# A two-layer hybrid trunk in split fp32: softmax scaling on ScalarE, another pace of the conv taps, roots by a power, 512-column feed-forward products, and a gather in halves

**Profile.** One profiled execution on the slowest core, in us unless ns is written; L12 is line 12 of the kernel. 1 busy time (PEld: TensorE's weight loads), 2 busy tenths in 40 slices (PEclk: granted clock), 3 DMA queues, 4 the chain that ended last, 5 costly groups with the idle time before them and its releaser, 6 DMA issues.

```text
span 1671.2 us, 27896 instructions
## 1 busy us (share of the span) xinstructions
PE 1636.0 (98%) x9226; PEld 1427.1 (85%) x9226; DVE 1399.1 (84%) x1687; ACT 1161.0 (69%) x1455; POOL 178.3 (11%) x161
## 2 busy tenths in 40 slices
PE   8899999999998999999999999999999999999996
PEld 8889999999898999788888888888888888888885
DVE  7998766555689976698999999998989998999997
ACT  5676544444466754388888887888888888888884
POOL 1534000000033421000000000000000000000101
PEclk9999999999999999999999999999999999999998
DMA  9865656666575456499999999999999999999993
GB/s 301 219 175 152 198 156 189 186 181 186 146 182 150 140 152 203 151 337 391 376 390 381 368 392 381 369 384 390 374 382 382 373 381 377 389 371 381 392 392 126
DMA packets 319817, 482.40 MB, mean 289 GB/s; under 512 B 15056, under 2 KB 162544, under 8 KB 319744
## 3 DMA queue, kind: packets, MB, share of 16 engines
q1 hardware_dynamic: 314752, 464.58, 80.2%
q0 software_dynamic: 4992, 16.88, 3.0%
HBM read 474.71 MB, written 6.69 MB: 288 GB/s over the span
## 4 chain that ended last, share of the span: by engine, by line
PE 90%; DVE 7%; ACT 1%; issue 1%; POOL 0%; DMA 0%; DVEq 0%; SPq 0%; ACTq 0%; POOLq 0%
PE bank L1227 29%; PE bank L1229 28%; PE bank L1228 28%; DVE wlo L699 2%; DVE cacc L808 2%; PE bank L1482 1%; PE bank L1336 1%; PE bank L1356 0%; DVE root L730 0%; DVE h L783 0%; ACT whi L415 0%; PE bank L1346 0%; PE bank L1474 0%; DVE rms L732 0%; POOL xn L1768 0%
## 5 line engine op out<-in xcount | busy, mean ns | idle before, releaser
L699 DVE TENSOR_TENSOR wlo<-raw,whi 128x1024 fp32r<-128x1024 f32 x882 | 1058.4, 1232 | 201.7 <-ACT whi L415 190.6
L415 ACT ACTIVATE whi<-raw 128x1024 fp32r<-128x1024 f32 x882 | 927.3, 1060 | 293.7 <-PE bank L1229 284.3
L1227 PE MATMUL bank<-whi,br_ab 128*128 128x512 f32 x968 | 382.7, 395 | 1.3 <-DVE br_ab L1003 1.1
L1229 PE MATMUL bank<-whi,br_ab 128*128 128x512 f32 x968 | 377.9, 390 | 0.0
L1228 PE MATMUL bank<-wlo,br_ab 128*128 128x512 f32 x968 | 377.2, 390 | 0.0
L1227 PE MATMUL bank<-x_hi,whi 128*128 128x256 f32 x1056 | 303.8, 288 | 12.8 <-DVE wlo L699 9.9
L1228 PE MATMUL bank<-x_lo,whi 128*128 128x256 f32 x1056 | 300.5, 285 | 0.0
L1229 PE MATMUL bank<-x_hi,wlo 128*128 128x256 f32 x1056 | 300.4, 284 | 0.0
L1227 PEld LDWEIGHTS bank<-x_hi,whi 128*128 128x128 f32 x1056 | 204.2, 193 | 16.9 <-DVE wlo L699 11.3
L1229 PEld LDWEIGHTS bank<-whi,br_ab 128*128 128x128 f32 x968 | 182.1, 188 | 38.7
L1227 PEld LDWEIGHTS bank<-whi,br_ab 128*128 128x128 f32 x968 | 182.3, 188 | 37.5 <-issue 1.9
(11 more groups left out here) (241 smaller groups left out, 1299.9 us busy)
## 6 DMA issues: line engine op xcount, KB each, us to landing
raw<-in_moe_w_gate_dram SPq DMA_DIRECT2D x224, 512.0 KB, 5.6
raw<-in_moe_w_up_dram SPq DMA_DIRECT2D x224, 512.0 KB, 6.3
raw<-in_moe_w_down_dram SPq DMA_DIRECT2D x224, 512.0 KB, 5.5
raw<-in_w_in_dram SPq DMA_DIRECT2D x104, 512.0 KB, 4.0
raw<-in_ffn_w_gate_dram SPq DMA_DIRECT2D x22, 512.0 KB, 3.9
raw<-in_ffn_w_up_dram SPq DMA_DIRECT2D x22, 512.0 KB, 3.9
raw<-in_ffn_w_down_dram SPq DMA_DIRECT2D x22, 512.0 KB, 3.5
raw<-in_w_out_dram SPq DMA_DIRECT2D x16, 512.0 KB, 4.1
```

Source lines behind the costliest of these rows:

```text
L415: act.activation(whi[:, u % SPLIT, :], raw[:, u % RAW, :], ACT.Copy).then_inc(hi_made, 1)
L699: dve.tensor_tensor(wlo[:, u % SPLIT, :], raw[:, u % RAW, :], whi[:, u % SPLIT, :], ALU.subtract).then_inc(lo_made, 1)
L1227: pe.matmul(out_ap, a[0], b[0], start=first, stop=False)
L1229: return pe.matmul(out_ap, a[1], b[0], start=False, stop=last)
```

**Timings so far.**

- median of 3 runs: 1672.89 us (1671.17 to 1673.23)
- profiled execution, time and span: 1672.82 us, 1671.2 us
- busy share PE, DVE, ACT, POOL: 98%, 84%, 69%, 11%
- mean granted clock of TensorE: 0.992
- chain that ended last: PE 90%, DVE 7%, ACT 1%, issue 1%
- in that chain, the conv taps on DVE (L808): 2%
- PE's matmuls waiting for DVE wlo L699: 9.9 us in 3 waits, the longest 4.7 us
- 78 to 85 us and 514 to 521 us, granted clock: 0.54 and 0.53
- 1st tile of the 4th RMSNorm: first step of the root, start of the scaling: 680.65 us, 682.71 us
- first gather product, first expert matmul: 700.29 us, 705.32 us
- 740 to 1600 us (experts): PE busy all the time

**Reference program.**

```python
D_MODEL, SEQ, DEPTH = 1024, 256, 2        # 256 tokens, two layers
for layer in range(DEPTH):
    xn = rms_norm(h, mix_norm_g[layer])
    a = xn @ w_in[layer]                  # 1024 x 6656
    # conv: GLU, causal depthwise conv of width 31 over 512 channels, LayerNorm, swish
    # sgu:  gelu, LayerNorm of v, mixing over 128 positions, product with u
    # attn: 8 heads of 64, softmax(scores + bias) @ v
    g = sigmoid(a[..., o3:] + b_gate[layer])
    h = h + (g0 * y_conv + g1 * y_sgu + g2 * y_attn) @ w_out[layer]
    xn = rms_norm(h, ffn_norm_g[layer])
    if layer == 0:
        h = h + (silu(xn @ wg) * (xn @ wu)) @ wd      # 1024 -> 2816 -> 1024
    else:
        h = h + moe_swiglu(xn, ...)       # top 2 of 8 experts, 1024 -> 3584 -> 1024
return rms_norm(h, final_norm_g)
```

**Patch.**

- Softmax: VectorE makes the reciprocal of the sums, and ScalarE scales the probabilities, which VectorE did.
- Conv taps on VectorE: two for each unit up to unit 14 and again from unit 19 on; before it was three up to unit 12, two up to 14, one from 19 to 24, two after that.
- The roots of the RMSNorms before the last: GpSimd raises to the power -0.5 and VectorE does one Newton step, where VectorE took a bit-pattern seed and three steps.
- Dense feed-forward: high and low part of x lie side by side, so w_hi meets both in one matmul of 512 columns, and w_lo meets x_hi in one of 256. VectorE adds the two halves of the bank (`ffn_sum`) before the silu and the product.
- Gather: k tiles 0 to 3 first for both high and low part, then 4 to 7; the six keep-warm calls ahead of it, and the wait for all slots behind it, are gone, and the wait for the flag comes after the experts.

```diff
@@ ScalarE @@
+                        if u == s + 2:
+                            act.wait_ge(s_inverse, heads + hd + 1)
+                            for q, (a, b) in enumerate(((0, 256), (256, 384))):
+                                act.activation(S[:, hd % 2, a:b], S[:, hd % 2, a:b], ACT.Copy,
+                                               scale=small[:, 16 + 2 * (hd % 2) + q:17 + 2 * (hd % 2) + q])\
+                                   .then_inc(p_ready, 1)
...
             def ffn_silu(f, turn=None):
-                u = FFN_BASE + (2 + 3 * (f - 1) if f else 0)
-                act.wait_ge(unit_used, at(u + 1, turn, 12))
-                if f >= 2 or turn is not None:
-                    act.wait_ge(a_read[1], at(FFN_A_BASE // 2 + f - 1, turn, 4))
-                act.activation(f_sl[:, f % 2, :], bank[0][:, 0:T], ACT.Silu).then_inc(a_read[0], 1)
+                act.wait_ge(a_read[0], at(FFN_A_BASE // 2 + f + 1, turn, 4))
+                act.activation(f_sl[:, f % 2, :], f_sl[:, f % 2, :], ACT.Silu).then_inc(gate_done, 1)
...
@@ VectorE @@
+            def shifted_sum(order, n, i):
+                dve.wait_ge(sumsq, 2 * n + i + 1)
+                dve.tensor_scalar(root[:, i, 1:2], small[:, i:i + 1], D * EPS, None, ALU.add).then_inc(sum_ready, 1)
+                order.mark(dve.tensor_scalar(root[:, i, 0:1], small[:, i:i + 1], -16.0, -16.0 * D * EPS,
+                                             ALU.mult, ALU.add))
+            def refine_root(order, n, i):
+                z, t, v = rms[:, i:i + 1], root[:, i, 3:4], root[:, i, 0:1]
+                dve.wait_ge(root_made, 2 * n + i + 1)
+                dve.wait_ge(order.sem, order.value())
+                order.link(dve.tensor_scalar(t, z, z, v, ALU.mult, ALU.mult))
+                order.link(dve.tensor_scalar(z, t, 48.0, z, ALU.add, ALU.mult))
...
                         if u == s + 2:
                             dve.wait_ge(s_exp, 2 * (heads + hd + 1))
-                            order.link(dve.reciprocal(small[:, 16 + par2:18 + par2], small[:, 12 + par2:14 + par2]))
-                            for q, (a, b) in enumerate(((0, 256), (256, 384))):
-                                dve.tensor_scalar(S[:, two, a:b], S[:, two, a:b],
-                                                  small[:, 16 + par2 + q:17 + par2 + q], None, ALU.mult)\
-                                   .then_inc(p_ready, 1)
+                            dve.reciprocal(small[:, 16 + par2:18 + par2], small[:, 12 + par2:14 + par2])\
+                               .then_inc(s_inverse, 1)
...
-                        pace = 3 if u < 13 else 2 if u < 15 else 0 if u < 19 else 1 if u < 25 else 2
+                        pace = 2 if u < 15 else 0 if u < 19 else 2
...
+            def ffn_sum(b, f, turn=None):
+                u = FFN_BASE + (2 + 3 * (f - 1) if f else 0) + b
+                dve.wait_ge(unit_used, at(u + 1, turn, 12))
+                dst = (f_sl, f_h)[b][:, f % 2, :]
+                dve.tensor_reduce(dst, bank[b][:, :].rearrange("p (s t) -> p t s", s=2), AX.X, ALU.add)\
+                   .then_inc(a_read[b], 1)
...
@@ TensorE @@
-                    if f == 0 and b == 0:
-                        ins = first_product(bank[b][:, 0:T], w, 1)
-                    else:
-                        ins = turned(bank[b][:, 0:T], w, 0, [xT_hi, xT_lo], KD)
+                    for k in range(KD):
+                        if f == 0 and b == 0:
+                            pe.wait_ge(xt_lo, KD + k + 1)
+                        pe.matmul(bank[b][:, 0:2 * T], w[0][:, k, :], xT_both[:, k, :, :], start=k == 0, stop=False)
+                        ins = pe.matmul(bank[b][:, 0:T], w[1][:, k, :], xT_hi[:, k, :],
+                                        start=False, stop=k == KD - 1)
...
-                    src, b = (tok_hi, tok_lo)[r // 2], bank[3] if r % 2 == 0 else bank[6]
+                    src, b = ((tok_hi, bank[3]), (tok_lo, bank[6]))[r % 2]
                     for q in range(4):
-                        k = 4 * (r % 2) + q
+                        k = 4 * (r // 2) + q
...
-            keep_warm(6)
             pe.wait_ge(tok_lo_s, 2)
 
             def experts(rnd):
                 gather(rnd)
                 pe.wait_ge(route_const, 3)
-                pe.wait_ge(flag_ready, 1)
-                pe.wait_ge(slots_a, 2 * NE * rnd + 2)
-                pe.wait_ge(slots_v, 2 * NE * rnd + 2)
-                expert_pair(MOE_BASE + MOE_UNITS * NE * rnd, NJ * NE * rnd)
+                expert_pair(MOE_BASE + MOE_UNITS * NE * rnd, NJ * NE * rnd, slots=NE * rnd)
...
@@ GpSimd @@
+            def norm_root(n):
+                for i in range(NT):
+                    pool.wait_ge(sum_ready, 2 * n + i + 1)
+                    pool.tensor_tensor(rms[:, i:i + 1], root[:, i, 1:2], minus_half[:, :], ALU.pow)\
+                        .then_inc(root_made, 1)
```

More of the change, by code:

```diff
@@ L111, in trunk @@
         wlo = sb("wlo", [P, SPLIT, UNIT], F32R)
-        x_hi = sb("x_hi", [P, 2048], F32R)
-        x_lo = sb("x_lo", [P, 2048], F32R)
+        x_parts = sb("x_parts", [P, 4096], F32R)
+        x_hi, x_lo = x_parts[:, 0:2048], x_parts[:, 2048:4096]
         br_ab = sb("br_ab", [P, 4096], F32R)
         br_c = sb("br_c", [P, 2048], F32R)
+        xT_both = x_parts[:, :].rearrange("p (s k t) -> p k s t", s=2, k=KD)
         xT_hi = x_hi[:, :].rearrange("p (k t) -> p k t", k=KD)
@@ L185, in trunk @@
         rms = sb("rms", [P, NT])
+        minus_half = sb("minus_half", [P, 1])
         router = v_att[:, 0, 0:64].rearrange("p (k e) -> p k e", k=KD)
@@ L232, in trunk @@
             sem("sumsq"), sem("xn_ready"), sem("xt_made"), sem("xt_hi"), sem("xt_lo"))
+        root_made, sum_ready = sem("root_made"), sem("sum_ready")
         first_tile_made, h_ready = sem("first_tile_made"), sem("h_ready")
@@ L243, in trunk @@
             sem("pt_made"), sem("pt_read"), sem("o_made"), sem("o_hi"), sem("o_lo"))
+        s_inverse = sem("s_inverse")
         mrg_ready, mrg_hi_s, mrg_lo_s = sem("mrg_ready"), sem("mrg_hi"), sem("mrg_lo")
         fh_hi_s, fh_lo_s = sem("fh_hi"), sem("fh_lo")
+        gate_done, f_mul = sem("gate_done"), sem("f_mul")
         wide_loaded, xg_ready, tok_hi_s, tok_lo_s, route_read = (
@@ L540, in ffn_silu @@
             def ffn_silu(f, turn=None):
-                u = FFN_BASE + (2 + 3 * (f - 1) if f else 0)
-                act.wait_ge(unit_used, at(u + 1, turn, 12))
-                if f >= 2 or turn is not None:
-                    act.wait_ge(a_read[1], at(FFN_A_BASE // 2 + f - 1, turn, 4))
-                act.activation(f_sl[:, f % 2, :], bank[0][:, 0:T], ACT.Silu).then_inc(a_read[0], 1)
+                act.wait_ge(a_read[0], at(FFN_A_BASE // 2 + f + 1, turn, 4))
+                act.activation(f_sl[:, f % 2, :], f_sl[:, f % 2, :], ACT.Silu).then_inc(gate_done, 1)
             def ffn_hi(f, turn=None):
-                act.wait_ge(a_read[1], at(FFN_A_BASE // 2 + f + 1, turn, 4))
+                act.wait_ge(f_mul, at(f + 1, turn, 4))
                 if f >= 2 or turn is not None:
@@ L622, in gather_read @@
                     act.wait_ge(gathered, 4 * rnd + r + 1)
-                    act.activation(slot_parts[r // 2][:, 0:4, :], bank[3][:, :], ACT.Copy).then_inc(slots_a, 1)
+                    k = slice(2 * r, 2 * r + 4)
+                    act.activation(slot_parts[0][:, k, :], bank[3][:, :], ACT.Copy).then_inc(slots_a, 1)
             norm_sums(0)
@@ L749, in rsqrt_steps @@
                 yield 1
-            def norm_scale(n, between=None):
-                sums = [small[:, i:i + 1] for i in range(NT)]
-                ready = lambda i: dve.wait_ge(sumsq, 2 * n + i + 1)
-                for i in rsqrt_steps(order, sums, 1.0 / D, ready, apart=between is not None):
+            def shifted_sum(order, n, i):
[9 more added lines that the diff above has]
+                order.link(dve.tensor_scalar(z, t, 48.0, z, ALU.add, ALU.mult))
+            def norm_scale(n, between=None):
+                shifted_sum(order, n, 0)
+                for i in range(NT):
+                    refine_root(order, n, i)
+                    if i == 0 and not between:
+                        shifted_sum(order, n, 1)
                     if n < 3:
@@ L966, in merged_lo @@
                    .then_inc(mrg_lo_s, 1)
-            def ffn_mul(f, turn=None):
[L970 to L974, removed]
+            def ffn_sum(b, f, turn=None):
[4 more added lines that the diff above has]
+                   .then_inc(a_read[b], 1)
+            def ffn_mul(f, turn=None):
+                dve.wait_ge(a_read[1], at(FFN_A_BASE // 2 + f + 1, turn, 4))
+                dve.wait_ge(gate_done, at(f + 1, turn, 4))
+                dve.tensor_tensor(f_h[:, f % 2, :], f_sl[:, f % 2, :], f_h[:, f % 2, :], ALU.mult)\
+                   .then_inc(f_mul, 1)
             def ffn_lo(f, turn=None):
@@ L983, in ffn_step @@
                 split_lo(u + AHEAD, turn)
+                ffn_sum(0, f, turn)
                 split_lo(u + 1 + AHEAD, turn)
```

(17 more changed lines are left out.)

**Forecast.** TensorE was taken to bound nearly the whole program, so shortening its queue ahead of the experts moves the end one for one. Mix layers 13 + feed-forward 4 + roots 2 + gather 1 = 20 us, giving 1653 us, range 1645 to 1663 us.

**Effect.** The edit hardly moved the run time (-0.42%).

The changed kernel takes 1664.59 us (median of 5 runs, 1663.89 to 1665.9), beside 1671.5 us for the kernel before on the same chip: a ratio of 0.9958, 95% interval 0.9945 to 0.997. It is 7 us faster, where 20 us were forecast; the profiled spans differ by 8.2 us (1671.2 and 1663.0), as the profiled execution of the kernel before took 1672.82 us, 1.3 us above that median.

The account below looks back on a forecast made before the run.

Parts of the forecast that it names:

- Mix layers, 13 us forecast: Two mix layers, LayerNorm of unit 15: TensorE's wait and slow stretch vanish, 6.6 us in each layer, 13 us.
- a wait of 4.68 us and the slow matmuls behind it: Mix layers: TensorE waits for a low part, then about 20 matmuls start 0.21 us apart, not 0.12, near 1.9 us more.
- VectorE can carry the taps that come back later: Mix layers: taps put off return later, but VectorE should carry them with eight heads' scalings gone.
- Nine taps of 709 ns, 6.4 us taken from VectorE ahead of the LayerNorm: Mix layers, unit 15: the new pace takes 6.4 us of taps from VectorE ahead of the LayerNorm, more than the wait.
- The eight heads' scalings as a relief of VectorE: Mix layers, softmax: scalings gone from VectorE, 0.6 us and more each, make room for the later taps.
- Feed-forward, 4 us forecast: Dense feed-forward: a k tile goes from 0.36 to 0.35 us; over 352 tiles about 4 us.
- VectorE has room for the sums: Dense feed-forward: VectorE has room for two more sums a slice; no size given.
- Roots, 2 us forecast: RMSNorm roots: eight VectorE steps, 2.06 us in the fourth norm, become three and a GpSimd power; 2 us for all four.
- The prediction's case for a slower kernel: GpSimd's power takes several us in every norm, later taps hold up the conv mean: about 1688 us; chance of slower 0.03.
- Gather, 1 us net forecast: Gather: earlier start and no wait for the last two copies give about 2 us; lower clock may take 1.

**Why the prediction was wrong.**

**The cause of the measured outcome.** The change made the kernel 7 us faster and not 20 because VectorE stayed the limit behind the LayerNorm of the mix layers. Up to the mixing product of unit 21 the layers got 5.8 and 6.3 us shorter; between that product and the transposes of head 2 they got 5.2 and 4.7 us longer. With the twelve taps that VectorE now does in units 19 to 24 left out of the computation, that second stretch is 27.5 us instead of 32.3 and 31.8, and the kernel takes 1656.1 us instead of 1664.6. Of the 8.2 us by which the profiled spans differ, about 2.5 come from the mix layers; the other 6 or so, from the roots, the feed-forward and the gather, are read from the trace and were not undone one by one.

**Mix layers, 13 us forecast, about 2.5 us measured (0.9 and 1.6): the step that failed.** The prediction said that a wait of 4.68 us and the slow matmuls behind it vanish in each layer and that VectorE can carry the taps that come back later. The first half held: the wait fell to 0.70 us and the clock stayed up (granted 1.00 from 75 to 80 us). The second did not. It compared VectorE's work over the whole layer and didn't ask where VectorE stands when TensorE arrives 7 us sooner. VectorE left the LayerNorm only 4.1 us sooner, 1.2 of them from the earlier start of the layer. In units 19 to 24 it then did twelve taps in 7.3 us where six had taken 2.9 us; it was 2.1 us ahead when it had read the banks of the mixing product, and 0.4 us at the softmax of head 1. So TensorE waited 2.38 us for these banks in both layers and went on at a lower clock, 0.50 granted behind the wait in the first layer. That clock is no cause of its own: with only the keep-warm calls ahead of the gather put back, the second layer ran at 1.00 behind the same wait, and the stretch still took 31.9 us. With the six taps of units 19 to 21 moved behind the reading of the banks, the wait for the banks was gone, but six waits for softmax probabilities of 8.9 us together stood in its place, and the time was 1667.8 us. With the old pace put back alone all stretches were those of the kernel before and the time was 1668.0 us; the new pace as a whole is worth 2.2 us in the trace. The taps are not all of it: the four splits behind the LayerNorm took 6.8 us instead of 5.7, so that 1.1 us of the lead of 4.1 were gone ahead of the first tap.

**Nine taps of 709 ns, 6.4 us taken from VectorE ahead of the LayerNorm: mis-sized.** The LayerNorm of the first layer began 3.8 us sooner (63.28 instead of 67.07 us), of which 1.2 came from ahead of the layer, so the taps gave 2.6 us. From 14 to 60 us VectorE's idle time ahead of its splits rose from 2.6 to 4.6 us, since it now kept up with ScalarE and waited for the high parts, and its taps took 827 ns on the mean there instead of 730.

**The eight heads' scalings as a relief of VectorE: right in kind, worth little.** Putting them back on VectorE gave 1665.4 us, no clear difference, and 0.9 us in the middle stretches of the trace. The heads' scalings come after the banks are freed, and for head 1 TensorE then waited on VectorE's scaling.

**Feed-forward, 4 us forecast, 2.0 measured.** The prediction took the difference of the rounded times of one k tile, 0.36 and 0.35 us, over 352 tiles; they were too coarse for a difference of that size. A slice of 16 tiles went from 8.50 to 8.39 us, 7 ns a tile and not 11, so about 2.4 us in all, and TensorE waited 0.69 us once, in the second slice, for a bank that VectorE's new sum freed behind three queued splits. That VectorE has room for the sums held for all later slices: no wait on them shows there.

**Roots, 2 us forecast, about 3.4 us by the trace.** The prediction counted eight VectorE steps that become three; the timelines have ten (680.65 to 682.71 us) and four. The power on GpSimd took 0.57 us (median of eight), and the first tile of the fourth norm went from the sum to its scaling in 1.41 us (673.84 to 675.25) instead of 2.06 us. The gains read from TensorE's starts are 1.2, 0.5 and 0.7 us for the first three norms and about 1 us for both tiles of the fourth. The prediction's case for a slower kernel had the power take several us, and a late conv mean. Neither came: no wait of TensorE on the conv mean shows at two taps a unit. (The 1688 us given for that case is also not the sum of its terms: 1673 us with 12 and 10 more, less 4 and 1 for feed-forward and gather, is 1690.)

**Gather, 1 us net forecast, about 0.5 by the trace.** It started sooner and its last copies were off the path, but without the keep-warm products it ran at a granted clock of 0.64 and took 5.46 us instead of 5.03. In four more executions of the same gather code, each in a kernel with another edit, it took 5.1 to 6.9 us. With the six calls put back alone it took 3.8 us, the expert matmuls behind it started at full clock, and the 12th of them came 2.2 us sooner. This is one run, of 1661.8 us. Here the prediction had allowed 1 us for the clock; the new order of the gather alone would have been worth more than the new order without the warm-up.

**What to carry to other kernels.**

A wait removed on the main engine brings that engine sooner to the next place where it needs the same helper. Before the whole wait is counted, follow the helper's own queue from there on. At each later handover the main engine can come sooner only by the helper's lead there and by the room that this handover had before: here 2.1 and 2.5 us at the banks, where TensorE came 6.9 us sooner and waited the rest. Work moved from one crowded stretch to the next is given back there, and a sum over the whole layer hides it.

**What the runs showed of the hardware.**

A split of 128x1024 on VectorE takes 1.2 us, but 2.3 us where it begins during an add of GpSimd. The timeline of both in the changed kernel:

```profile
95.37 1.50 POOL L1730 TENSOR_TENSOR cacc<-cacc,stat 128x512 f32<-128x512 f32 x1 [4.69 <-ACT stat L453]
95.64 2.31 DVE L708 TENSOR_TENSOR wlo<-raw,whi 128x1024 fp32r<-128x1024 f32 x1
97.87 1.21 DVE L886 TENSOR_TENSOR br_ab<-v_sgu,br_ab 128x1024 fp32r<-128x1024 f32 x1
```

The add ends at 96.87 us, and from there to the end of the split it is 1.08 us, about one undisturbed split: it looks as if the split waited the add out. By the Trainium skill, "SBUF — State Buffer", section "Who interferes with whom", a VectorE instruction with two inputs in SBUF contends with a GpSimd instruction that reads SBUF, and the pair of ports that they share is an exclusive lock; the trace agrees with it here, at 2.31 beside 1.21 us. The pairs of taps took 1.9 us or 0.87 us in the same stretch, so the mean of 709 ns a tap that the forecast used mixed a price with and one without such an add. In the first layer both pairs of 1.9 us (at 80.44 and 99.01 us) overlap an add (80.36 and 99.21 us). What the contention costs the kernel as a whole was not tried.

The clock after a wait was not the same in each execution. The changed kernel and the one with the keep-warm calls ahead of the gather put back have the same code in the mix layers and the same waits of 2.38 us. In the first layer TensorE's starts were 0.43 us apart behind that wait up to 95.2 us in one and up to 93.1 us in the other; in the second layer the granted clock from 522 to 528 us was 0.72 in one and 1.00 in the other. The Trainium skill, "TensorE: Matmul & The Clock Gate", section "What's actually happening", has the clock follow how busy the array was lately, and says that the count of slow matmuls at the start of one and the same kernel varies from run to run. The traces agree in so far as the count varied here too, behind a wait in the middle of the kernel.
